# Three output-weight loads moved among the MLP's slabs, and two low halves made by DMA in place of GpSimd

## The diff under test

Three loads of the output weights of group 0 stand ahead of other slabs: b12 ahead of up 3 (it was gate 3), b22 ahead of up 4 (it was up 3), b11 ahead of up 2 (it was gate 4). b21 stays. The loads of b12 and b22 in group 0 now wait for `r_bc_done`, as that of b11 does, in place of `ckv_mm`. And `added` takes in the up slab of chunk 0 in groups 1 and 2 (`g == 0` counts as 1, so group 0 still starts at chunk 1); their remainders are so made by ScalarE's negated copy and a DMA, and no longer by GpSimd.

```diff
-    added = [slab_of(LAST, ("up", g, c)) for g in range(len(LG)) for c in range(1, LG[g])]
+    added = [slab_of(LAST, ("up", g, c)) for g in range(len(LG)) for c in range(g == 0, LG[g])]
...
-    B_LOADS = ((("gate", 3), ("up", 3), ("gate", 4), ("gate", 6)), (("gate", 1), ("up", 1), ("gate", 2), ("gate", 3)))
+    B_LOADS = ((("up", 3), ("up", 4), ("up", 2), ("gate", 6)), (("gate", 1), ("up", 1), ("gate", 2), ("gate", 3)))
...
                     elif name == "b21":
                         sp.wait_ge(S["hk_evac"], 2 * NT)
-                    elif name == "b11":
+                    else:
                         sp.wait_ge(S["r_bc_done"], past(LAST, "r_bc_done") + 2)
-                    else:
-                        sp.wait_ge(S["ckv_mm"], past(LAST, "ckv_mm") + 2 * MT)
```

## The computation

```python
def conv_glu_ffn(h_norm, w_in, conv_w, conv_b, w_out):
    gate, up = jnp.split(h_norm @ w_in, 2, axis=-1)
    S = gate.shape[1]
    padded = jnp.pad(gate, ((0, 0), (CONV_WIDTH - 1, 0), (0, 0)))
    conv = conv_b
    for t in range(CONV_WIDTH):
        conv = conv + padded[:, t:t + S, :] * conv_w[t]
    return (jax.nn.silu(conv) * up) @ w_out

def reference(...):
    for l in range(DEPTH):
        ...
        h = h + conv_glu_ffn(rms_norm(h, norm_ffn[l]), w_ffn_in[l], ffn_conv_w[l], ffn_conv_b[l], w_ffn_out[l])
    return h
```

## The kernel as it stood

| what | value |
|---|---|
| median of the runs | 1406.85 us (1406.38 to 1410.89) |
| profiled execution, own time | 1406.85 us |
| its span in the trace | 1405.1 us |
| TensorE matmuls (PE) busy | 1384.1 us, 99% |
| VectorE, ScalarE, GpSimd busy | 845.7, 666.8, 584.9 us |
| PE busy, 1060 to 1100 us | 39.03 of 40.00 us |
| PE's waits for DMA `w_lo<-raw`, 1030 to 1400 us | 1.2 us, 2 times, longest 1.0 us |
| DMA share and rate, 1020 to 1060 us | 0.18, 53 GB/s |
| DMA share and rate, 1060 to 1100 us | 0.82, 224 GB/s |
| mean granted TensorE clock | 0.997 |

### One profiled run, no edit

How to read it: one execution, slowest core, us unless ns; L and a number is a source line. 1 busy time by engine, 2 the same in 40 slices (tenths; PEclk the granted TensorE clock), 3 DMA queues, 4 the chain that set the end, 5 groups by cost and what they waited for, 6 DMA issues and landing times. The chain is left out here.

```text
span 1405.1 us, 17644 instructions
## 1 busy us (share of the span) xinstructions
PE 1384.1 (99%) x6797; PEld 1135.0 (81%) x6797; DVE 845.7 (60%) x1267; ACT 666.8 (47%) x1128; POOL 584.9 (42%) x347
## 2 busy tenths in 40 slices
PE   8999999999999999999999999999999999999998
PEld 6888768887788888888888887788877878888887
DVE  4584775565785305664174655746656695598487
ACT  6647482755432212223256464736655443444333
POOL 5645663552444444444445457635422202220320
PEclk9999999999999999999999999999999999999999
DMA  6332002332243333332333220123327626651531
GB/s 173 99 93 70 30 30 84 113 106 60 75 120 91 97 98 94 101 105 83 99 96 98 84 76 16 46 75 121 105 60 204 167 50 191 151 124 60 165 90 60
DMA packets 179043, 135.65 MB, mean 97 GB/s; under 512 B 14961, under 2 KB 152976, under 8 KB 178960
## 3 DMA queue, kind: packets, MB, share of 16 engines
q1 hardware_dynamic: 175664, 124.55, 29.9%
q0 software_dynamic: 2736, 9.96, 3.6%
q10 hardware_dynamic: 560, 0.01, 0.0%
HBM read 122.44 MB, written 2.10 MB: 89 GB/s over the span
## 5 line engine op out<-in xcount | busy, mean ns | idle before, releaser
L691 POOL TENSOR_TENSOR w_lo<-raw,w_hi 128x1024 fp32r<-128x1024 f32 (+3 forms) x187 | 447.6, 2397 | 684.7 <-ACT w_hi L1356 683.1
L771 PE MATMUL bank<-x_hi,w_hi 128*128 128x512 f32 x944 | 371.8, 394 | 4.4 <-issue 1.6
L775 PE MATMUL bank<-x_hi,w_lo 128*128 128x512 f32 x944 | 368.0, 390 | 0.0
L773 PE MATMUL bank<-x_lo,w_hi 128*128 128x512 f32 x944 | 367.9, 390 | 0.0
L1356 ACT ACTIVATE w_hi<-raw 128x1024 fp32r<-128x1024 f32 (+2 forms) x205 | 212.8, 1039 | 215.0 <-PE bank L775 210.7
L771 PEld LDWEIGHTS bank<-x_hi,w_hi 128*128 128x128 f32 x944 | 177.6, 188 | 48.5 <-issue 8.8
L773 PEld LDWEIGHTS bank<-x_lo,w_hi 128*128 128x128 f32 x944 | 177.7, 188 | 37.2 <-issue 1.2
L775 PEld LDWEIGHTS bank<-x_hi,w_lo 128*128 128x128 f32 x944 | 177.5, 188 | 37.0
L1889 DVE TENSOR_TENSOR h<-h,bank 128x512 f32<-128x512 f32 x48 | 31.8, 681 | 105.2 <-PE bank L775 105.1
L1707 ACT ACTIVATE conv<-conv 128x512 f32<-128x512 f32 x44 | 27.8, 632 | 137.1 <-DVE conv L2237 137.1
L2232 DVE TENSOR_TENSOR gate_in<-bank,r_bc 128x512 f32<-128x512 f32 x44 | 30.3, 689 | 83.6 <-PE bank L775 72.0
(11 more groups left out here) (343 smaller groups left out, 2472.5 us busy)
## 6 DMA issues: line engine op xcount, KB each, us to landing
raw<-in_w_ffn_in SPq DMA_DIRECT2D x88, 512.0 KB, 3.9
raw<-in_w_in SPq DMA_DIRECT2D x27, 512.0 KB, 3.8
raw<-in_w_ffn_out SPq DMA_DIRECT2D x20, 512.0 KB, 3.6
w_lo<-raw POOLq DMA_DIRECT2D x19, 512.0 KB, 7.1
raw<-in_w_mix_out SPq DMA_DIRECT2D x16, 512.0 KB, 3.8
raw<-in_w_ca_kv SPq DMA_DIRECT2D x32, 256.0 KB, 3.2
raw<-in_w_ca_q SPq DMA_DIRECT2D x8, 512.0 KB, 3.4
raw<-in_w_ca_out SPq DMA_DIRECT2D x8, 512.0 KB, 3.9
```

The costliest lines, as they stand in the source:

```text
L691: pool.tensor_tensor(w_lo[gi % SPLIT][:, c0:n], whole[:, c0:n], w_hi[gi % SPLIT][:, c0:n].bitcast(f32), ALU.subtract).then_inc(S["lo_split ...
L771: pe.matmul(o, ah, bh, start=first, stop=False, skip_group_check=shared_bank)
L773: pe.matmul(o, ah, bl, start=False, stop=False, skip_group_check=shared_bank)
L775: mm = pe.matmul(o, al, bh, start=False, stop=last, skip_group_check=shared_bank)
```

## A guess before measuring

The prediction took TensorE, 99% busy in the last layer's gated MLP, as the bound, so its waits add to the end. 7 plus 2 us gave about 1415.8; it predicted 1415.5 us, 8 in 10 between 1410.5 and 1419.5.

## Measured

Change in run time: +1.0%.

The changed kernel takes 1422.59 us in the median (1420.9 to 1426.72), the kernel before 1406.7 us (the 1406.85 us of the table above is its profiled execution): a ratio of 1.0104, 95% interval 1.009 to 1.0118. It is slower by some 15.9 us, where about 9 us had been predicted.

A forecast was written before the change was run, and what follows sets the result against it.

The forecast's parts named there:

- The moved loads: First group, last layer: up slab 2 requested after the norm, negated 7 us later; nearly all 7 us paid at up 3.
- The DMA low halves: First up slab of second and third groups: stall of 0.3 to 2.4 us each, 2 us for both.
- The landing time: Second group's first up slab: low half issued near 1180.0 lands after 7.0 to 9.1 us; TensorE wants it at 1186.72.
- The counter-case: First group: b11 and up slab 2 land in 3.8 us, later slack eats most of the shift, ending at 1409.0 us.

## Looking back

### Why the direction was right and the size wrong

**What the change costs, outright.** It costs 15.9 us, in two separate pieces. Moving the loads alone took the kernel from 1406.53 to 1414.4 us, since up slab 2 is asked for only after the row norm and behind b11. Making two more low halves (the remainders `w_lo`) by DMA alone took it to 1414.85 us, since they land up to 9.4 us after their issue, beside the loads of b11. TensorE, 99% busy before, pays both as waits for weights, and the second piece also in matmuls at the lower clock.

**The moved loads: right, 7 us predicted, 7.0 us by the trace.** The prediction said that with b11 ahead of up slab 2, SyncE asks for that slab only after the row norm, behind 1 MB of b11, and that the lateness is handed on through ScalarE's SiLU of chunk 0 to the low half of up slab 3, where TensorE pays it. In the changed kernel ScalarE waited 6.95 us for the slab, where it had waited none, and the stretch from the norm to the second group of chunks grew from 115.55 to 122.59 us. With the moved loads but b11 just behind up slab 2, all of it was gone: 1406.66 us against 1406.53. SyncE's wait for the norm by itself, with b11 left where it was, took 1410.76 us against 1407.02; by the difference, the transfer of b11 in the queue is the rest. Within this stretch TensorE also waited 4.7 us and ran up slab 2 at the lower clock for 2.4 us more than usual, which the prediction did not foresee. Neither adds to the stretch: with TensorE kept at work during the wait by throwaway matmuls, the clock stayed up and TensorE only waited longer ahead of up slab 3 (1.74 us in place of 0.73), whose first matmul came 23.5 us after the negation of up slab 2, against 23.2 us without them.

**The DMA low halves: wrong in size, 2 us predicted for both groups, 8.8 us measured** (5.0 and 3.8 us by stretch). This is the term that failed, and it failed twice.

- The landing time. The prediction took 7.0 to 9.1 us, from DMAs of the first group, and settled on 1 us of wait per group. Here the low half is issued within 0.7 us of the loads of up slab 1 and of b11, and it landed after 9.4 and 8.9 us, so that TensorE waited 3.1 and 2.5 us. With the low halves made by DMA and b11 loaded one chunk later, the low half landed after 5.6 us, the wait for it was gone, and the kernel took 1407.85 us, within the interval the same as before. In the changed kernel no packet of it moved in the first 4.8 us, while SyncE's loads moved 1.02 MB; with b11 away it began after some 2.2 us. The crowd was readable ahead. SyncE's own rows of the kernel before have b11 (`b_x`) of the second group at 1180.08, where the low half was to be issued near 1180.0. And the prediction's longest landing, 9.1 us, is that of the one low half which already had b11 beside it, issued at 1069.39:

```profile
1069.62 6.52 SPq L536 DMA_DIRECT2D b_x<-in_w_ffn_out  x2
...
1180.08 1.09 SPq L536 DMA_DIRECT2D b_x<-in_w_ffn_out  x2
```

  The Trainium skill says in "DMA: Bandwidth & Descriptors", under "Queues, rings and completion order", that each DMA engine takes turns between the queue rows that it has work for. The trace agrees for the second half of the transfer alone, where GpSimd's queue moved 0.52 MB and SyncE's 0.55; in the first 4.8 us all turns were SyncE's.
- The clock. The prediction added up waits only. Behind each of the two waits the granted clock fell to its lower level (0.50), and the 24 matmuls of the slab took 7.15 and 7.16 us in place of 5.44: 1.7 us more each. When TensorE was given throwaway matmuls during the same waits, the clock stayed at 1.00 and the 24 matmuls took 5.53 us. In the second group the wait (3.26 us by the starts of the slabs) and the slow slab (1.71) make up the whole 5.0 us; in the third they are 2.66 and 1.72 us, of which 0.6 us came back behind the last output products. The Trainium skill, in "TensorE: Matmul & The Clock Gate", Part 1, describes a gate that lets TensorE's clock through at half or at full rate by how busy it has been. The rows agree, with 0.50 and 1.00 as the levels.

**The counter-case**, that up slab 2 lands sooner in an emptier queue and later slack eats most of the shift, did not come about: ScalarE waited 6.95 us, and of the 7 us nothing came back. With the moved loads alone the stretches of the second and third group were equal to before to within 0.1 us.

**What stays open.** In the third group, the kernel with the DMA low halves alone waited 2.29 us without a fall of the clock, while the changed kernel waited 2.50 us with one. Which of two waits of nearly one length lowers the clock was not settled. Nor was it shown why the low half moves nothing at first, only that this lasts longer with b11 asked for beside it.

### What to carry to other kernels

In a queue that issues in program order, a load that needs a late event belongs behind the loads that do not need it, even when it is wanted soon itself: one place in the order was worth 7 us here. Before a copy is put on the DMA engines for an engine's sake, look at what is issued in the same microsecond, and size it by a landing in that crowd (9.1 us in the kernel before, 9.4 us here) and not by a median over calmer ones. A wait of a few microseconds of TensorE can cost more than itself, as it may come back at half clock, but only where TensorE's own matmuls set what is waited for next.

### What was not expected of the hardware

- Low halves of the same 512 KB by the same kind of DMA landed after 5.6 us with b11 out of the way and after 9.4 us with it. In the latter case not one packet moved in the first 4.8 us, while 1.02 MB of SyncE's loads did.
- Waits of 2.5 to 4.7 us were followed by the lower granted clock, at a cost of 1.7 to 2.6 us on the next 24 matmuls (2.6 us with the moved loads alone); one of 2.29 us was not.
